# Eight tiles finished by VectorE alone, with the gate stores, a weight load, an activation table and two presums moved

## The chip, the cores and the metric

The kernel runs on one core of one Trainium2 chip. The metric is device time in microseconds (us) from launch to the last write, on that core; the figure of a kernel is the median of its runs. The core has five engines with a queue of instructions each: TensorE (PE; its weight loads are shown as PEld), VectorE (DVE), ScalarE (ACT), GpSimd (POOL) and SyncE (SP, used here only to issue transfers). They meet through semaphores. Transfers are issued by SP, ScalarE or GpSimd and carried by 16 DMA engines.

## The reference, cut to what matters

One encoder layer on 1024 tokens of width 1024: three mixers side by side, an output projection, then a mixture of 32 experts of which each token uses two, then a last norm. The change lies in the end of the experts and in the last norm:

```python
# h: the normed rows (1024 x 1024); each token has 2 experts and 2 gates
def expert_block(args):
    tok, wt, e = args
    xb = h_pad[tok]
    yb = (jax.nn.silu(xb @ w1[e]) * (xb @ w3[e])) @ w2[e]
    return yb * wt[:, None].astype(yb.dtype)
...
x = x + (sum over a token's two experts of gate * expert(h))
return rmsnorm(x, norm_f_g)     # x * rsqrt(mean(x * x) + 1e-6) * g
```

All of it is float32.

## The kernel before, in words

All the code named here is in one function, `experts_and_sum` (from L2345). Each engine has a program of its own, written out by hand in the order in which it runs; there is no scheduler. What sets the order between engines is the semaphores.

**Experts.** Each expert n (0 to 31) has one block of 128 row slots. GpSimd gathers its rows (L2583), TensorE turns them and multiplies by w1 and w3. To keep float32 accuracy in three fast passes, ScalarE rounds each piece of the weights (`split`, L2700, eight pieces of 128 x 1024 for an expert) and VectorE takes the rest (L2803, a subtraction of two tensors in SBUF). Then ScalarE and VectorE form the activation, TensorE turns it (L2643) and multiplies by w2 (L2652, "down"). ScalarE copies half of the down result and VectorE the other half into `yo`, and ScalarE issues the store of the 128 x 1024 rows (512 KB) to DRAM (L2756). The weights of expert n + 2 are loaded by SP (L2341, 2 MB each for w1, w3, w2) as soon as the room of expert n is free: w1 and w3 after the splits of n (`low`), w2 after the down product of n (`down_done`).

**Gates of the last two experts.** Experts 30 and 31 (`LAST`) are not stored. Their rows stay in SBUF as a rounded and a rest part (`yh`, `yl`), scaled by their gates, and reach the token tiles by a product with a 0/1 matrix (`own_rows`, L2662). Their gates go through DRAM: VectorE computes `eg` for all tokens while it works on expert 28 (`gates_of_last`, L2868), ScalarE issues eight stores to `slot_gates` behind the row store of expert 28 (L2757 to L2761), and GpSimd reads them back by slot (L2588).

**Gathering.** Once the row stores of all experts up to 29 have landed (`stored`, two semaphores), GpSimd gathers for each of the 8 token tiles its two expert rows (L2603, 16 gathers of 512 KB, tile by tile). They land in room that the weights leave free, so some of them wait for `low` or `down_done` of the last experts too.

**Sum and norm.** For tiles 0 to 6 VectorE adds the two gathered rows times their gates into the residual x2 (`add`, L2893: tile 0 beside expert 30, tiles 1 to 3 beside expert 31, tiles 4 to 6 behind it). TensorE computes the own rows of each tile into one of three PSUM areas in turn, and VectorE adds that to x2 (L3018). Tile 7 is summed on TensorE as a whole: residual and gathered rows times a diagonal of gates (`gathered_rows`, L2676 and L2678), then its own rows, in a PSUM area of its own (`ph2`). The tiles are finished in the order 0, 1, 2, 3, 7, 4, 5, 6 (`ORDER_OUT`). For each, ScalarE squares and sums the row (L2792) and takes the root (L2794), VectorE inverts it (L3008). Tiles 1, 3, 4, 5, 6 are then scaled by root and norm weights in one VectorE operation (L3012); for tiles 0, 2 and 7 (`BY_POOL`) ScalarE scales by the root (`scale_rows`, L2782) and GpSimd multiplies by the weights (L2610). SP stores each tile in that order (L2575).

**A branch.** `beyond` (L2435) reads a count from SBUF on every engine and, only if some expert has more than 128 tokens, runs extra blocks behind an `If`. Here the count is zero, but each engine passes the branch. Behind it the compiler takes ScalarE's activation table as unknown.

Of the kernel before, what the change touches and what calls it, by code (L numbers as in the profile page):

```python
# [22 lines left out]
P = 128  # L23
# [3 lines left out]
NT = L // P  # L27
# [1157 lines left out]
TILE_ORDER = [3, 4, 2, 5, 1, 6, 0, 7]  # L1185
# [751 lines left out]
EXPERTS = GROUPS * PER_GROUP  # L1937
# [406 lines left out]
def experts_and_sum(nc, A, S, sem, w_in, out):  # L2344
# [3 lines left out]
    with ctx:  # L2348
# [33 lines left out]
        y_in = [sem(f"z_y_in{t}", True) for t in range(NT)]  # L2382
        diag_ready, z_full, summed, root_ready, inverted = (sem(f"z_{n}") for n in ("diag", "full", "summed", "root", "inverted"))
        scaled, normed, normed_pool, out_stored = (sem(f"z_{n}") for n in ("scaled", "normed", "normed_pool", "out_stored"))
        eps_ready = sem("z_eps_ready")
        BY_POOL = (0, 2, 7)
        x_in, x_used = S.x_in, sem("e_x_used")
# [168 lines left out]
        with nc.Block() as block:  # L2556
            @block.sync
            def _(e):
# [3 lines left out]
                for n in range(EXPERTS - 2):  # L2562
                    for k, (done, count) in enumerate(((low, n * PIECES + RING), (low, n * PIECES + PIECES),
                                                       (down_done, n + 1))):
                        e.wait_ge(done, count)
                        load_matrix(e, A, room, k, n % 2, n + 2, w_in[n % 2][k])
                e.wait_ge(low, LAST[1] * PIECES + PIECES)
                e.dma_start(gb, A["norm_f_g"].to_broadcast([P, D])).then_inc(gb_in, 16)
# [44 lines left out]
            def _(e):  # L2613
# [65 lines left out]

                e.wait_ge(rows_ready, 1)  # L2680
                for i, t in enumerate(ORDER_OUT):
                    if t == 2:
                        e.wait_ge(y_in[NT - 1], 32)
                        e.wait_ge(diag_ready, 1)
                        gathered_rows(0)
                    if t == NT - 1:
                        gathered_rows(1)
                    elif t >= 3:
                        e.wait_ge(summed, t - 2)
# [7 lines left out]
            def _(e):  # L2697
# [11 lines left out]
                def expert(j, n, half_n, next_half):  # L2709
# [46 lines left out]
                    e.dma_start(S.ys[ds(n, 1), :, :].rearrange("o p d -> (o p) d"), yo[j][:, :]).then_inc(stored[j], 16)  # L2756
                    if n == EXPERTS - 4:  # L2757
                        e.wait_ge(eg_ready, 1)
                        for t in range(NT):
                            e.dma_start(S.slot_gates[TILE_ORDER[t] * P:(TILE_ORDER[t] + 1) * P, :], eg[:, t, :]  # L2760
                                        ).then_inc(eg_stored, 16)  # L2761

# [11 lines left out]
                run_experts(e, expert)  # L2774
                e.wait_ge(eps_ready, 1)
                e.activation(rs[:, 0:1], eps[:, :], ACT.Sqrt)
                beyond_scalar(e)

# [420 lines left out]
```

## Time and profile before

| what | us |
|---|---|
| median of 3 runs | 1720.89 (1718.04 to 1722.92) |
| the profiled execution: its own time | 1717.17 |
| its span in the profile | 1715.2 |
| TensorE busy | 1613.3 (94% of the span) |
| VectorE busy | 1126.1 (66%) |
| ScalarE busy | 831.9 (48%) |
| GpSimd busy | 277.4 (16%) |
| chain that ended last: TensorE's share | 34% |

Times in the rows below are microseconds from the start of the span. Busy shares say which engine has most work on the whole; they don't say what the last 100 us wait for. For that one reads the chain of waits (followed back from the last instruction), then the timeline of each engine there: a row gives start, duration, engine, line and operation, and in square brackets how long the engine sat idle before it and who ended that. Queue entries such as ACTq or SPq are the issuing of a transfer, not the transfer.

### The profile page before, as it was taken

Reading aid. Unit: us, or ns where it says so; the run is one execution under the profiler, and the core shown is the slowest. Engines: PE = TensorE matmul, PEld = TensorE weight load, DVE = VectorE, ACT = ScalarE, POOL = GpSimd, SP = SyncE. Lnnn points to the kernel's source line nnn. Section 1 sums busy time; section 2 is a strip of 40 time slices with the busy share of each in tenths; the row PEclk is TensorE's granted clock in tenths of the full one; section 3 lists DMA queues with packets and bytes.
Section 4 is the critical chain, followed back from the end, with each engine's and each line's share of the span. In section 5 each row is a group of like instructions: output and inputs, shape, how many; then the busy total and the mean of one; then the engine's idle time right before and its main releaser. Section 6 shows DMA issues by size and latency. Waiting matters only on the chain. (4 is left out here: it accounts for less than half of the span.)

```text
span 1715.2 us, 44769 instructions
## 1 busy us (share of the span) xinstructions
PE 1613.3 (94%) x19118; PEld 1232.3 (72%) x19118; DVE 1126.1 (66%) x1824; ACT 831.9 (48%) x1355; POOL 277.4 (16%) x262
## 2 busy tenths in 40 slices
PE   6999999998999699999977996999999999999996
PEld 4767777787664599999976885667766776676663
DVE  5558889865666356676666655656665666567677
ACT  5346666622443345445443224555555555456544
POOL 0020000001000245455520001001000100011042
PEclk9999999999999799999988997999999999999998
DMA  5223546335234245565543247999999999999974
GB/s 190 78 98 103 148 116 164 105 117 196 74 111 187 82 160 182 173 197 164 189 150 120 74 160 305 380 368 382 389 389 375 379 389 382 387 375 376 384 238 188
DMA packets 160370, 386.91 MB, mean 226 GB/s; under 512 B 68903, under 2 KB 116391, under 8 KB 145800
## 3 DMA queue, kind: packets, MB, share of 16 engines
q1 hardware_dynamic: 146520, 340.28, 54.6%
q0 software_dynamic: 8272, 29.50, 4.4%
q10 hardware_dynamic: 5472, 15.74, 2.3%
q8 instruction: 64, 1.05, 0.2%
q14 instruction: 42, 0.34, 0.1%
HBM read 294.77 MB, written 55.06 MB: 204 GB/s over the span
## 5 line engine op out<-in xcount | busy, mean ns | idle before, releaser
L2803 DVE TENSOR_TENSOR e_rl<-proj,e_rh 128x1024 fp32r<-128x1024 f32 x256 | 306.6, 1223 | 116.1 <-ACT e_rh L2700 115.2
L2700 ACT ACTIVATE e_rh<-proj 128x1024 fp32r<-128x1024 f32 x256 | 263.0, 1057 | 63.9 <-PE e_ph L52 53.4
L2652 PE MATMUL e_py<-mix,proj 128*128 128x512 f32 x512 | 225.0, 592 | 0.7 <-issue 0.7
L52 PE MATMUL e_ph<-e_rh,e_xh 128*128 128x512 f32 x512 | 219.6, 429 | 5.3 <-DVE e_xl L2810 2.9
L52 PE MATMUL e_ph<-e_rh,e_xl 128*128 128x512 f32 x512 | 201.6, 394 | 0.0
L52 PE MATMUL e_ph<-e_rl,e_xh 128*128 128x512 f32 x512 | 200.6, 392 | 0.0
L52 PE MATMUL a_b<-a_xh,a_wh 128*128 128x512 f32 x432 | 176.9, 410 | 0.5 <-DVE a_wl L597 0.5
L2652 PEld LDWEIGHTS e_py<-mix,proj 128*128 128x128 f32 x512 | 97.0, 190 | 110.7 <-issue 108.1
L52 PE MATMUL a_b<-a_xh,a_wl 128*128 128x512 f32 x432 | 169.3, 392 | 0.0
L52 PE MATMUL a_b<-a_xl,a_wh 128*128 128x512 f32 x432 | 169.0, 391 | 0.0
L2583 POOL DMA_INDIRECT proj<-h_rows,ids x32 | 60.5, 1890 | 507.5 <-ACTq L2704 501.2
L52 PEld LDWEIGHTS e_ph<-e_rh,e_xh 128*128 128x128 f32 x512 | 97.4, 190 | 32.0 <-issue 9.7
L1848 ACT ACTIVATE s_th<-s_lv 128x512 f32<-128x512 f32 x128 | 69.9, 599 | 103.0 <-PE s_lv L1595 89.6
L52 PEld LDWEIGHTS e_ph<-e_rl,e_xh 128*128 128x128 f32 x512 | 97.0, 190 | 24.7 <-issue 7.4
L52 PEld LDWEIGHTS e_ph<-e_rh,e_xl 128*128 128x128 f32 x512 | 96.7, 189 | 21.6
L52 PEld LDWEIGHTS a_b<-a_xh,a_wh 128*128 128x128 f32 x432 | 81.6, 189 | 37.9 <-issue 21.9
L1717 DVE TENSOR_TENSOR s_xx<-s_lv,s_eyes 128x256 f32<-128x256 f32 x160 | 63.0, 420 | 53.6 <-PE s_lv L1575 45.7
L52 PEld LDWEIGHTS a_b<-a_xl,a_wh 128*128 128x128 f32 x432 | 81.7, 189 | 17.8 <-issue 2.2
L52 PEld LDWEIGHTS a_b<-a_xh,a_wl 128*128 128x128 f32 x432 | 81.5, 189 | 17.8
L2754 ACT ACTIVATE e_yo<-e_py 128x512 f32<-128x512 f32 x30 | 17.9, 598 | 144.8 <-PE e_py L2652 144.8
L2993 DVE COPY e_yo<-e_py 128x512 f32<-128x512 f32 x30 | 20.8, 692 | 91.6 <-PE e_py L2652 91.6
L1913 POOL TENSOR_TENSOR s_al<-proj 128x512 f32<-128x512 f32 x64 | 79.9, 1278 | 0.0
(440 smaller groups left out, 3285.7 us busy)
## 6 DMA issues: line engine op xcount, KB each, us to landing
proj<-in_moe_w SPq DMA_DIRECT2D x64, 2048.0 KB, 16.1
mix<-in_moe_w SPq DMA_DIRECT2D x32, 2048.0 KB, 9.8
proj<-scan_operands SPq DMA_DIRECT2D x64, 320.0 KB, 4.1
expert_rows<-e_yo ACTq DMA_DIRECT2D x30, 512.0 KB, 11.9
proj<-in_w_in SPq DMA_DIRECT2D x27, 512.0 KB, 4.0
proj<-proj SPq DMA_DIRECT2D x16, 768.0 KB, 4.0
s_rec<-proj SPq DMA_DIRECT2D x16, 768.0 KB, 5.4
scan_operands<-late SPq DMA_DIRECT2D x40, 256.0 KB, 2.6
```

The lines of the kernel that those rows point to most:

```text
L52: m = e.matmul(out, lhs[a], rhs[b], start=first and n == 0, stop=last and n == 2)
L1717: e.tensor_tensor(xx[:, g, :, :, :].rearrange("p b q c -> p b (q c)"), lv[g][:, :, 0:2 * CH], eyes[:, :, :].rearrange("p (b q) c -> p b (q ...
L1848: e.activation(th[:, g, :, :, :, :].rearrange("p b k q c -> p b (k q c)"), both[g], ACT.Copy).then_inc(th_kept, 1)
L1913: e.tensor_tensor(al[:, l - 1, :, :], ab, bcast(level[:, l, :], 2 * HU), ALU.mult).then_inc(al_ready, 1)
L2583: e.indirect_dma_start(xg[n % 2], None, S.h2d, bass.IndirectOffsetOnAxis(ap=S.ids[:, n:n + 1], axis=0)).then_inc(x_in[n % 2], 16)
L2652: m = e.matmul(py[h][:, :], at[:, k, :], w2[j][:, k, h * HALF:(h + 1) * HALF], start=(k == 0), stop=(k == KF - 1))
L2700: e.activation(rh[s % RING][:, :], piece(j, s), ACT.Copy).then_inc(high, 1)
L2754: e.activation(yo[j][:, 0:HALF], py[0][:, :], ACT.Copy).then_inc(y_kept, 1)
L2803: e.tensor_tensor(rl[s % RING][:, :], piece(j, s), rh[s % RING][:, :].bitcast(F32), ALU.subtract).then_inc(low, 1)
L2993: e.tensor_copy(yo[j][:, HALF:D], py[1][:, :]).then_inc(y_kept, 1)
```

## The change

Five edits, all in the last four experts and behind them:

1. The eight stores to `slot_gates` move from ScalarE's program (behind the row store of expert 28) to SP's, behind the load of w3 for expert 30 and ahead of the load of w2 for expert 30.
2. SP's last weight load (w2 of expert 31) waits, besides `down_done`, until the row store of expert 29 has landed.
3. TensorE's two `gathered_rows` (six products of tile 7) move to the head of the sum, before the own rows of tile 0; their wait for the last gather moves along.
4. `BY_POOL` is empty: VectorE does L3012 for all eight tiles; ScalarE's three scalings and GpSimd's three products are gone.
5. On ScalarE the root of `eps`, which brings in the table of the square root, moves behind the branch.

```diff
-        BY_POOL = (0, 2, 7)
+        BY_POOL = ()
...
                         e.wait_ge(done, count)
+                        if n == EXPERTS - 3 and k == 2:
+                            e.wait_ge(stored[1], (NP - 1) * 16 + 16)
                         load_matrix(e, A, room, k, n % 2, n + 2, w_in[n % 2][k])
+                        if n == EXPERTS - 4 and k == 1:
+                            e.wait_ge(eg_ready, 1)
+                            for t in range(NT):
+                                e.dma_start(S.slot_gates[TILE_ORDER[t] * P:(TILE_ORDER[t] + 1) * P, :], eg[:, t, :]
+                                            ).then_inc(eg_stored, 16)
...
                 e.wait_ge(rows_ready, 1)
+                e.wait_ge(y_in[NT - 1], 32)
+                e.wait_ge(diag_ready, 1)
+                for h in range(2):
+                    gathered_rows(h)
                 for i, t in enumerate(ORDER_OUT):
-                    if t == 2:
-                        e.wait_ge(y_in[NT - 1], 32)
-                        e.wait_ge(diag_ready, 1)
-                        gathered_rows(0)
-                    if t == NT - 1:
-                        gathered_rows(1)
-                    elif t >= 3:
+                    if 3 <= t < NT - 1:
                         e.wait_ge(summed, t - 2)
...
-                    if n == EXPERTS - 4:
-                        e.wait_ge(eg_ready, 1)
-                        for t in range(NT):
-                            e.dma_start(S.slot_gates[TILE_ORDER[t] * P:(TILE_ORDER[t] + 1) * P, :], eg[:, t, :]
-                                        ).then_inc(eg_stored, 16)
...
                 e.wait_ge(eps_ready, 1)
+                beyond_scalar(e)
                 e.activation(rs[:, 0:1], eps[:, :], ACT.Sqrt)
-                beyond_scalar(e)
```

VectorE's program at the end, as one piece of the difference: `proj` holds the rows of x2, `z_rs` the roots, `e_py`, `e_tp`, `e_pa` are the PSUM areas of the own rows.

```order
 L3018 TENSOR_TENSOR proj<-e_py,proj 128x1024
 L3008 RECIPROCAL z_rs<-z_rs 128x1
+L3012 SCALAR_TENSOR_TENSOR proj<-proj,z_rs 128x1024
 L3018 TENSOR_TENSOR proj<-e_tp,proj 128x1024
 L3008 RECIPROCAL z_rs<-z_rs 128x1
 L3012 SCALAR_TENSOR_TENSOR proj<-proj,z_rs 128x1024
 L3008 RECIPROCAL z_rs<-z_rs 128x1
+L3012 SCALAR_TENSOR_TENSOR proj<-proj,z_rs 128x1024
 L3018 TENSOR_TENSOR proj<-e_pa,proj 128x1024
```

The two added rows are the scaling of tiles 0 and 2; a third one, of tile 7, stands further down in the same way, and nothing else of VectorE's program moves.

ScalarE's program at the same place, before: `over` is the count that the branch reads, `z_ss` the sums of squares.

```order
L2776 ACT_TABLE_LOAD
L2776 ACTIVATE z_rs<-z_eps 128x1
L2437 TENSOR_LOAD over
...
L2438 UNCONDITIONAL_BRANCH
L2792 ACT_TABLE_LOAD
L2792 ACTIVATE proj,z_ss<-proj 128x1024
L2794 ACT_TABLE_LOAD
L2794 ACTIVATE z_rs<-z_ss,z_eps 128x1
L2792 ACTIVATE proj,z_ss<-proj 128x1024
```

And after:

```order
L2438 UNCONDITIONAL_BRANCH
L2777 ACT_TABLE_LOAD
L2777 ACTIVATE z_rs<-z_eps 128x1
L2792 ACTIVATE proj,z_ss<-proj 128x1024
L2794 ACTIVATE z_rs<-z_ss,z_eps 128x1
L2792 ACTIVATE proj,z_ss<-proj 128x1024
L2794 ACTIVATE z_rs<-z_ss,z_eps 128x1
```

The table load stands behind the branch, once, and the two loads inside the first square and root are gone.

TensorE's program behind the branch, before: `e_xh`, `e_xl`, `e_rh`, `e_rl` are the four parts of the own rows, `z_diag` the diagonal of gates.

```order
L2438 UNCONDITIONAL_BRANCH
L2662 MATMUL e_tp<-e_xh,z_rows_10044 128x512
...
L2662 MATMUL e_pa<-e_rl,z_rows_10045 128x512
L2676 MATMUL e_ph<-proj,ident 128x512
L2678 MATMUL e_ph<-proj,z_diag 128x512 x2
L2662 MATMUL e_py<-e_xh,z_rows_10044 128x512
```

And after:

```order
L2438 UNCONDITIONAL_BRANCH
L2683 MATMUL e_ph<-proj,ident 128x512
L2685 MATMUL e_ph<-proj,z_diag 128x512 x2
L2683 MATMUL e_ph<-proj,ident 128x512
L2685 MATMUL e_ph<-proj,z_diag 128x512 x2
L2669 MATMUL e_tp<-e_xh,z_rows_10044 128x512
```

All six products of tile 7 now stand ahead of every own row, and so does their wait for the last gather.

## Rows read from the trace of the kernel before

**Rows 1.** The chain of waits, expert 29 to the sum: start us, us, what

```profile
1640.48 9.74 DMA expert_rows<-e_yo
...
1675.87 9.03 DMA proj<-expert_rows,place
...
1689.43 1.90 PE e_py L2662 x8
```

**Rows 2.** Timeline of ScalarE, experts 28 to 30: start, us, engine, line, [idle before]

```profile
1617.43 0.60 ACT L2754 ACTIVATE e_yo<-e_py 128x512 f32<-128x512 f32 x1 [4.83 <-PE e_py L2652]
...
1618.54 4.56 ACTq L2760 DMA_DIRECT2D slot_gates<-z_eg  x8
1623.14 2.00 ACT L2700 ACTIVATE e_rh<-proj 128x1024 fp32r<-128x1024 f32 x2 [5.11 <-PE e_ph L52]
...
1639.76 0.60 ACT L2754 ACTIVATE e_yo<-e_py 128x512 f32<-128x512 f32 x1 [4.82 <-PE e_py L2652]
...
1659.00 1.27 ACT L2749 ACTIVATE e_xh<-e_py,z_gs 128x512 fp32r<-128x512 f32 x2 [4.89 <-PE e_py L2652]
```

**Rows 3.** Timeline of VectorE, gates of the last two experts

```profile
1608.88 0.18 DVE L2873 TENSOR_TENSOR z_eg<-z_eg 128x16 f32<-128x16 f32 x1
```

**Rows 4.** One stretch: busy by engine, then granted clock, DMA share, GB/s

```profile
1638.00:1640.00 2.00, 2.00 (x7) 0.98 (x6) 0.24 (x1) 0.24 (x1) 0.00 (x0) 1.00 0.00 0
```

**Rows 5.** The eight output stores (L2575): time to landing

```profile
DMA to landing us min/median/max: 2.6/3.6/4.1
```

**Rows 6.** The 16 gathers by line: duration ns min/median/max, first and last start

```profile
L2603 POOL DMA_INDIRECT proj<-expert_rows,place x12: 937/1028/5012, 1651.1 to 1675.9; - x12
L2603 POOL DMA_INDIRECT mix<-expert_rows,place x4: 967/1053/1056, 1668.9 to 1672.9; - x4
...
DMA to landing us min/median/max: 4.3/7.4/9.9
```

**Rows 7.** Timeline of GpSimd and of VectorE beside the gathers

```profile
1641.93 0.95 POOL L2588 DMA_INDIRECT z_gs<-slot_gates,ids  x1 [37.70 <-DMA slot_gates<-z_eg]
...
1653.69 5.01 POOL L2603 DMA_INDIRECT proj<-expert_rows,place  x1 [0.30 <-issue]
...
1646.01 2.44 DVE L2803 TENSOR_TENSOR e_rl<-proj,e_rh 128x1024 fp32r<-128x1024 f32 x2
...
1653.27 4.63 DVE L2803 TENSOR_TENSOR e_rl<-proj,e_rh 128x1024 fp32r<-128x1024 f32 x4
...
1662.80 1.23 DVE L2803 TENSOR_TENSOR e_rl<-proj,e_rh 128x1024 fp32r<-128x1024 f32 x1 [0.16 <-ACT e_rh L2700]
...
1667.75 5.36 DVE L2893 SCALAR_TENSOR_TENSOR proj<-proj,z_gate 128x1024 f32<-128x1024 f32 x4
```

**Rows 8.** Timeline of VectorE, the last adds, sums and scalings

```profile
1677.90 2.63 DVE L2893 SCALAR_TENSOR_TENSOR proj<-proj,z_gate 128x1024 f32<-128x1024 f32 x2
...
1687.61 1.23 DVE L3018 TENSOR_TENSOR proj<-e_tp,proj 128x1024 f32<-128x1024 f32 x1 [1.64 <-issue]
1688.75 1.22 DVE L3018 TENSOR_TENSOR proj<-e_pa,proj 128x1024 f32<-128x1024 f32 x1
...
1704.58 1.28 DVE L3012 SCALAR_TENSOR_TENSOR proj<-proj,z_rs 128x1024 f32<-128x1024 f32 x1
...
1706.03 3.30 DVE L3012 SCALAR_TENSOR_TENSOR proj<-proj,z_rs 128x1024 f32<-128x1024 f32 x1
...
1709.50 1.28 DVE L3012 SCALAR_TENSOR_TENSOR proj<-proj,z_rs 128x1024 f32<-128x1024 f32 x1
```

**Rows 9.** Timeline of ScalarE, the squares and roots

```profile
1688.91 1.28 ACT L2792 ACT_TABLE_LOAD   x1 [10.20 <-DVE proj L3018]
...
1693.08 1.06 ACT L2792 ACTIVATE proj<-proj 128x1024 f32<-128x1024 f32 x1
...
1694.67 1.06 ACT L2792 ACTIVATE proj<-proj 128x1024 f32<-128x1024 f32 x1
```

**Rows 10.** Timeline of TensorE, the first product of tile 7

```profile
1684.94 1.12 PE L2676 MATMUL e_ph<-proj,ident 128*128 128x512 f32 x2 [3.86 <-DMA proj<-expert_rows,place]
```

## The prediction

> **What bounds the kernel now.** I read the chain of waits first, because it tells which engine's work ended last, stage by stage. Up to the row store of expert 29 the chain runs on TensorE, with one gap behind expert 28. From there to the sum it is not TensorE's: the store of expert 29 takes 9.74 us to land, then come the 16 gathers one behind the other, the last of them lands 9.03 us after its issue at 1675.87, and only then the presums of tile 7 begin [rows 1]. The last pieces of the chain are VectorE's sums and scalings [rows 8]. So three stages, three different bounds, and the timelines of the engines show each.
>
> The gap: the down results of experts 28, 29 and 30 reach ScalarE at 1617.43, 1639.76 and 1659.00 [rows 2]. Expert 29 takes 22.33 us, expert 30 takes 19.24. In the longer one ScalarE issues the eight gate stores for 4.56 us while TensorE waits for its splits; the next split starts at 1623.14 [rows 2].
>
> The gathers: GpSimd needs 1.03 us for one (median of twelve) and 0.30 to the next, some 1.3 us each, but one took 5.01 us [rows 6, 7]. It started at 1653.69, under a run of four splits of VectorE that began at 1653.27 and lasted 4.63, and ended 0.80 us behind that run [rows 7]. A gather that meets a running split waits for its end and 0.8 us more. A gather beside the adds (two SBUF inputs too, but the other operation) does not: the four on `mix` between 1668.9 and 1672.9 took 967 to 1056 ns, while adds ran from 1667.75 for 5.36 us [rows 6, 7].
>
> The end: VectorE's first sum starts at 1687.61, its last scaling ends at 1709.50 + 1.28 = 1710.78, together 23.17 us, and the span ends 4.4 us later [rows 8].
>
> **The change part by part.** Sums are made against the profiled execution (1717.17 us, span 1715.2), which lies 3.7 below the median of 1720.89; I carry the differences over to the median.
>
> *Gate stores.* Off ScalarE, expert 29 should take what expert 30 takes: 22.33 - 19.24 = **-3.1 us** for all of TensorE's work behind it. On SP the eight issues stand between the loads of w3 and w2 for expert 30. The w3 load needs a split that VectorE does ahead of the gates, so SP then waits for the gates at 1609.06 [rows 3] and issues for some 4.56 us, until 1613.6. Next on SP is the w2 load, which needs the down product at 1617.43: 3.8 us of cover. Should the cover be gone, three weight loads would start late by what is missing; their experts use them a whole expert later, so the first microseconds would still cost nothing. The stores now leave 9.5 us earlier than before (1623.1). That matters too: GpSimd reads the gates ahead of the gathers and waited for the stores until 1641.93 [rows 7], which would be too late for what follows.
>
> *The last weight load.* Shifted by 3.1, the store of expert 29 goes at 1637.4. Before, the w2 load stood right ahead of it; otherwise the DMA engines were idle then (share 0.00 from 1638 to 1640) [rows 4]. With the load behind it the store has the nearest cost in the output stores of the same size: 2.6 to 4.1 us, median 3.6 [rows 5]. The other end is 9.74. I take 3.6, because the queues were empty: landing at 1641.0, first gather at 1641.9 (before: 1650.22, then 1651.1). The load itself starts 4 us later than it would; its first user is the down product of expert 31, more than an expert later, so this costs nothing, and some 15 us more would be needed before it did.
>
> *Gathers.* By the same shift the splits beside them run at 1642.9 to 1645.4 (two), 1650.2 to 1654.8 (four) and 1658.3 to 1660.9 (two apart, the last of which is 1662.80 before) [rows 7]. Counting from 1641.9 with 1.3 us each: the second gather is held to 1646.1, the sixth to 1655.6, the ninth to 1660.3, the tenth to 1661.7, then six free ones; the last is issued at 1668.5. The waits for room are met by then. Landing costs 7.4 (median) to 9.03 us [rows 1, 6]: **1675.9 to 1677.5** in place of 1684.9.
>
> *Presums at the head.* TensorE is through with the last expert shortly ahead of VectorE's last adds (1677.90 - 3.1 = 1674.8 [rows 8]) and now waits there for the last gather. Its six presums took 4.53 us after an idle of 3.86 (1684.90 to 1689.43), an own tile 1.90 [rows 1, 10]; I take both prices, since the idle time will be alike. Tile 2 is then ready 4.53 + 3 x 1.90 = 10.2 us behind the last landing, 1686.1 to 1687.7.
>
> *VectorE at the end.* Its last adds stand behind the last down result: 1677.90 - 3.1 = 1674.8, and the first sum follows 9.71 us later, branch included, at 1684.5 [rows 8]. From there the list is seven sums at 1.14 (1687.61 to 1688.75) and eight times invert and scale at 1.45 (1704.58 to 1706.03): 19.6 us, in place of 23.17 [rows 8]: **-3.6 us**. This counts the three added scalings at 1.3 each as work of VectorE; they are paid by the waits that vanish: for presums ahead of tile 2, for two table loads, and for GpSimd's product, which held a scaling of 1.28 for 3.30 [rows 8]. Tile 7's scaling reads PSUM, which no row shows; a sum that reads PSUM takes 1.22 and a scaling in SBUF 1.28, so I take 1.28, and it could be 0.1 off either way. For VectorE not to wait, tile 2 must be ready at 1684.5 + 2.3 = 1686.8. By the landing that costs 0 to 0.9; I take **+0.5**.
>
> *ScalarE.* Without three scalings its pitch is 1.59 a tile (1693.08 to 1694.67), 12.7 for eight, so it stays ahead of VectorE's 19.6 [rows 9]. The table is now loaded behind the branch while it waits; two loads of 1.28 leave the path [rows 9]. Had they stayed, the first root would come at 1689.8 for a scaling due at 1687.9; that 1.9 is inside the 3.6.
>
> *Stores.* The last four tiles were finished close together and their stores queued; now they come 1.45 us apart. The last landing goes from the upper end (4.1) to the median (3.6): **-0.5** [rows 5], bounds 0 and -1.5.
>
> Sum: -3.1 - 3.6 - 0.5 = -7.2 without the landing's cost, and with its +0.5 **-6.7 us**: a span of 1708.5, 1710.5 for the profiled execution, and 1720.9 - 6.7 = **1714.2** for the median.
>
> **The rivals.** *The store lands no faster* (other traffic, not the load, held it). First gather at 1648.0, held at 1650.6 and 1658.5; last one at 1672.4, landed about 1680.6, 4 us past the point where VectorE waits: -7.2 + 4.1 = -3.1, 1717.8. For it: DMA engines are busy again from 1640 on; against: they were idle just before [rows 4].
>
> *The stall behind expert 28 stays*, because its splits wait for weights or because SP's queue is late. Then only the end gains: -3.6, 1717.3. Against it: the split waited for ScalarE's own queue [rows 2].
>
> *The gathers do not move at all* while the presums do: last landing 1684.9, tile 2 at 1695.1, 8.3 us late: -7.2 + 8.3 = +1.1, 1722.0.
>
> *Slower: the adds hold the gathers.* The gathers now run beside VectorE's adds for tiles 1 to 3, from 1664.7 to 1672.7. If an add held a gather as a split does, the thirteenth would end at 1673.5, the fifteenth at 1681.0 behind the next adds, the last be issued at 1681.3 and land at about 1689.5; TensorE stands in front of all own rows until then, 12.9 us past 1676.6. That gives -7.2 + 12.9 = +5.7, 1726.6; from a landing at 1683.8 on the change loses, and from 1689 on by more than 0.3%. The rows speak against it (967 to 1056 ns beside adds) [rows 6]. The Trainium skill, page "SBUF — State Buffer", section "Who interferes with whom", states it as a rule: a VectorE instruction with two inputs in SBUF contends with a GpSimd instruction that reads SBUF, and the one that comes second is blocked until the first ends. The trace agrees for the subtraction of the splits and disagrees for the add, so I give it little.
>
> **How the numbers follow.** About 0.3% (5.2 us) is what a measurement of this kernel can tell from no change. Forecast 0.68, own range 1712.0 to 1716.5 (store lands at 2.6 and last store at -1.5; or everything 2 us later); some six sevenths of it lie beyond 5.2 us. Store no faster 0.14; stall stays 0.08; gathers don't move 0.05; adds hold gathers 0.05. Faster 0.58; within 0.3%: 0.10 + 0.14 + 0.08 + 0.05 = 0.37; slower 0.05. The range for 8 in 10 takes in the first two rivals: 1711.5 to 1718.5.
>
> **What would show it.** Right: expert 29 at about 19.2 us; the row store of expert 29 landing in about 3.6 us and the first gather near 1642; a second, a sixth and a ninth gather of 2 to 5 us beside splits, none beside adds; the last landing near 1677 and TensorE idle some 3 us before the presums; VectorE from its first sum to its last scaling without a wait of note in about 19.6 us; no table load behind 1685. Wrong: VectorE waiting for TensorE in its first three sums (gathers late), a gather of several us beside L2893, or an expert 30 or 31 that waits for weights.

## The result, and the profile after

The changed kernel takes 1711.98 us (median of five runs, 1708.65 to 1715.13) against 1720.89 us before (five runs, 1718.04 to 1727.33): ratio 0.9942, interval 0.9925 to 0.996. Measured again beside the experiments, the same code gave 1711.51 against 1720.1, ratio 0.995 (0.9933 to 0.9968). So it is 8.6 to 10 us faster. The forecast was 6.7 us; by the first ratio the time is 1710.9, below the low end of the range (1711.5); the median of 1711.98 itself lies just above that end.

The single profiles mislead here. The trace of after has a span of 1713.3 us and that of before 1715.2: 1.9 us apart. After's profiled execution (1715.13) is the slowest of its five runs; before's (1717.17) is faster than any of its timed ones (1718.04 and up). And over all traces of this study the time up to expert 0's first row gather varies from 1040.3 to 1044.8 us, although no edit touches any instruction ahead of it. So I count from that gather to the end of the span, below called the **rest**: 673.05 in the trace of before (1715.2 - 1042.15), 669.24 in that of after (1713.3 - 1044.06), 673.61 and 665.56 in second traces of the same two codes.

ScalarE of after, experts 28 and 29 (timeline: start us, us, engine, line, [idle before]), to be held against [rows 2]:

```profile
1619.40 0.60 ACT L2759 ACTIVATE e_yo<-e_py 128x512 f32<-128x512 f32 x1 [4.83 <-PE e_py L2659]
1620.12 0.34 ACTq L2761 DMA_DIRECT2D expert_rows<-e_yo  x1
1620.78 1.06 ACT L2705 ACTIVATE e_rh<-proj 128x1024 fp32r<-128x1024 f32 x1 [0.79 <-PE e_ph L52]
...
1638.62 0.60 ACT L2759 ACTIVATE e_yo<-e_py 128x512 f32<-128x512 f32 x1 [4.83 <-PE e_py L2659]
```

The split follows the row store at once, where before the eight issues stood between them for 4.56 us. Expert 29 takes 19.22 us instead of 22.33.

GpSimd of after, gates and gathers, and VectorE beside them; before's are [rows 7]:

```profile
1625.89 1.84 POOL L2595 DMA_INDIRECT z_gs<-slot_gates,ids  x1 [19.70 <-DMA slot_gates<-z_eg]
...
1646.01 0.94 POOL L2610 DMA_INDIRECT proj<-expert_rows,place  x1 [17.02 <-DMA expert_rows<-e_yo]
...
1652.38 5.22 POOL L2610 DMA_INDIRECT proj<-expert_rows,place  x1 [0.30 <-issue]
...
1667.77 0.97 POOL L2610 DMA_INDIRECT mix<-expert_rows,place  x1 [0.30 <-issue]
...
1670.40 1.05 POOL L2610 DMA_INDIRECT proj<-expert_rows,place  x1 [0.30 <-issue]
...
1652.16 4.62 DVE L2803 TENSOR_TENSOR e_rl<-proj,e_rh 128x1024 fp32r<-128x1024 f32 x4
...
1666.65 8.07 DVE L2893 SCALAR_TENSOR_TENSOR proj<-proj,z_gate 128x1024 f32<-128x1024 f32 x6
```

The gates are read 16 us earlier. One gather still waits 5.22 us under the run of four splits; beside the six adds (8.07 us) gathers take 0.97 to 1.05. That looks like no hold at all, and is one; the experiment with gaps shows why it is so short.

The end of the chain of waits of after (start us, us, what), against [rows 1]:

```profile
1668.27 7.11 PE e_py L2659 x16
1675.37 3.46 issue
1678.83 2.04 PE e_ph L2683 x2
1680.88 3.41 PE e_ph L2685 x4
1684.29 1.05 PE e_ph L2683 x2
1685.34 1.72 PE e_ph L2685 x4
1687.05 1.83 PE e_tp L2669 x8
1688.88 1.81 PE e_pa L2669 x8
1690.69 1.83 PE e_py L2669 x8
1692.52 0.02 issue
1692.54 1.22 DVE proj L3018
```

TensorE stands 3.46 us in front of tile 7's presums, until the last gather (issued at 1670.40) has landed. Then the first half of them takes 5.45 us (2.04 + 3.41) and the second half 2.77. VectorE waits in front of each of the next three own tiles:

```profile
1688.99 1.22 DVE L3018 TENSOR_TENSOR proj<-e_tp,proj 128x1024 f32<-128x1024 f32 x1 [4.12 <-PE e_tp L2669]
1690.73 1.23 DVE L3018 TENSOR_TENSOR proj<-e_pa,proj 128x1024 f32<-128x1024 f32 x1 [0.52 <-PE e_pa L2669]
...
1708.60 1.29 DVE L3012 SCALAR_TENSOR_TENSOR proj<-proj,z_rs 128x1024 f32<-128x1024 f32 x1
```

And the same place by stretches (busy by engine PE, PEld, DVE, ACT, POOL, then granted clock, DMA share, GB/s):

```profile
1680.00:1682.00 2.00, 2.00 (x4) 0.83 (x3) 1.93 (x2) 0.00 (x0) 0.00 (x0) 0.50 0.00 0
...
1686.00:1688.00 2.00, 2.00 (x8) 1.32 (x7) 0.00 (x0) 0.00 (x0) 0.00 (x0) 1.00 0.01 4
```

The granted clock behind the idle time is 0.50, the 1.2 GHz level, and 1.00 again from 1686 on. So this trace shows a gain of only 3.8 to 4.4 us in the rest, with 5.2 us of VectorE's idle time in it (4.12 + 0.52 + 0.59), of which 1.65 stand in the second trace too. The second trace of the same code shows neither; TensorE's presums in it, then VectorE's sums:

```profile
1675.43 1.10 PE L2683 MATMUL e_ph<-proj,ident 128*128 128x512 f32 x2 [0.75 <-issue]
1676.36 1.88 PE L2685 MATMUL e_ph<-proj,z_diag 128*128 128x512 f32 x4
...
1685.82 1.23 DVE L3018 TENSOR_TENSOR proj<-e_tp,proj 128x1024 f32<-128x1024 f32 x1 [1.65 <-issue]
1704.13 1.28 DVE L3012 SCALAR_TENSOR_TENSOR proj<-proj,z_rs 128x1024 f32<-128x1024 f32 x1
```

TensorE waits 0.75 us, both halves run at full clock, VectorE doesn't wait for TensorE in its sums, and from its first sum to the end of its last scaling it needs 1705.41 - 1685.82 = 19.59 us. Its rest is 665.56, 7.5 to 8.0 us less than before's.

What the runs gave, "rest" and the others from one trace each, in us; gathers, first sum and last scaling are counted from the same landmark, "tail" is from the last scaling to the end:

| kernel | ratio to before (interval) | rest | last gather issued | first sum | last scaling ends | tail |
|---|---|---|---|---|---|---|
| before | 1 | 673.05 | 633.72 | 645.46 | 668.63 | 4.42 |
| before, again | 0.9998 (0.9988 to 1.0009) | 673.61 | 633.68 | 645.71 | 667.78 | 5.83 |
| after | 0.9942 (0.9925 to 0.996) | 669.24 | 626.34 | 644.93 | 665.83 | 3.41 |
| after, again | 0.995 (0.9933 to 0.9968) | 665.56 | 623.74 | 642.48 | 662.07 | 3.49 |
| only edits 4, 5 | 0.9972 (0.9957 to 0.9986) | 668.36 | 632.91 | 644.95 | 665.32 | 3.04 |
| edit 1 undone | 0.9961 (0.9947 to 0.9976) | 668.1 | 626.71 | 645.46 | 665.06 | 3.04 |
| edit 2 undone | 0.9972 (0.996 to 0.9984) | 672.67 | 630.71 | 648.36 | 669.25 | 3.42 |
| edit 3 undone | 0.9959 (0.9944 to 0.9975) | 667.03 | 625.84 | 641.94 | 663.64 | 3.39 |
| gaps between splits | 0.993 (0.9914 to 0.9945) | 664.77 | 620.51 | 641.74 | 661.34 | 3.43 |
| presums behind tile 2 | 0.9935 (0.9919 to 0.9952) | 664.82 | 621.84 | 641.82 | 661.42 | 3.40 |

### The profile page after: what moved, and what is told of

The parts are those of the page before. It is cut to its first block and busy times, and to the rows that moved or that the text cites. A ratio compares the mean times of both kernels' runs of the same rounds, so it can differ in the third digit from the quotient of the medians.

```text
span 1713.3 us, 44768 instructions
## 1 busy us (share of the span) xinstructions
PE 1614.6 (94%) x19118; PEld 1234.5 (72%) x19118; DVE 1127.6 (66%) x1827; ACT 826.5 (48%) x1350; POOL 270.3 (16%) x259
## 3 DMA queue, kind: packets, MB, share of 16 engines
q8 instruction: 64, 1.05, 0.2%
## 6 DMA issues: line engine op xcount, KB each, us to landing
expert_rows<-e_yo ACTq DMA_DIRECT2D x30, 512.0 KB, 11.9
```

## The experiments

**The two kernels again**, unchanged, beside the first experiments.

> The kernel before once more, for a second trace. In its first trace the span from the first row gather of expert 0 to the end is 673.1 us, in the first trace of the change 669.2: only 3.8 less, while the medians differ by 8.9. Theory 'the front scatters': all code ahead of the experts is the same in both, and its length differs from run to run by some us; then this trace again shows 673 us from the first gather on, and the time before it (1042.2 in the first trace) moves by 1 to 5 us. Rival 'the end of the kernel before scatters': its chain through store, gathers and presums is at times longer than in the first trace; then the front is 1042 to 1044 again and the part behind it is over 675. Ratio to the kernel before 1.000 in both.

> The change once more, for a second trace. Theory 'the front scatters': from the first row gather of expert 0 to the end 669 us again, TensorE's presums at the head take 8.2 us again and VectorE waits some 5 us in its first three sums; ratio to the kernel before 0.9977 (669.2 - 673.1 = -3.8 us) with the scatter of the front on top, 0.995 to 1.000. Rival 'the end of the kernel before scatters': ratio 0.994 again, as first measured.

Measured: 1720.28 and 1711.51 us (before's runs of that set: 1720.1). The difference in time repeats. Neither theory held as it stood: the front did move (1044.79 and 1043.34 up to the landmark, 1042.15 and 1044.06 in the first traces) and before's rest did not, but the two traces of after differ by 3.7 us in the rest. Why they do shows in the rows of the second one. GpSimd, then VectorE:

```profile
1651.55 1.95 POOL L2610 DMA_INDIRECT proj<-expert_rows,place  x1 [0.30 <-issue]
1653.80 1.97 POOL L2610 DMA_INDIRECT proj<-expert_rows,place  x1 [0.30 <-issue]
...
1651.47 4.62 DVE L2803 TENSOR_TENSOR e_rl<-proj,e_rh 128x1024 fp32r<-128x1024 f32 x4
```

The same run of four splits. In the first trace a gather began 0.22 us behind the run's start (1652.38 and 1652.16) and was held to 0.82 us past its end. Here one began 0.08 us behind it, was held by the first split alone, and the next one by the third alone. Over the twelve traces with this run as it stands (drains put aside), eight have a gather that began 0.21 to 1.07 us behind the run's start: all eight were held to 0.80 to 0.83 past its end. Four have one that began 0.08 or 0.09 behind: all four were held by one split. Of the six traces with both edit 1 and edit 2, two are of the first kind and four of the second.

**Gaps between the splits.** A drain between the splits that VectorE does beside expert 30, so that they no longer stand back to back:

```diff
                     ahead(0)
+                    if n == LAST[0]:
+                        d()
                     ahead(1)
...
                         ahead(s)
+                        if n == LAST[0]:
+                            d()
```

> The change with a drain of VectorE between its splits beside expert 30 (four in a row and two in a row, otherwise back to back). Theory 'a gather can only begin between two splits, and where it came some 0.2 us behind the first of a run, it waited for the whole run (5.2 us), where it came 0.1 us behind, for one (1.95)': with gaps every gather gets through behind one split, no gather takes over 2.1 us, the last one is issued 623.7 or earlier behind the first row gather, TensorE waits under 1 us for it, the part from the first row gather to the end is 665.6 us in every trace. Rival 'the gap of a drain is too short, or something else holds the gather': one gather of 5 us again and 669.

Measured: 1709.12 us, ratio 0.993. VectorE, then GpSimd:

```profile
1649.07 5.16 DVE L2803 TENSOR_TENSOR e_rl<-proj,e_rh 128x1024 fp32r<-128x1024 f32 x4
...
1651.51 0.94 POOL L2610 DMA_INDIRECT proj<-expert_rows,place  x1 [0.30 <-issue]
1652.75 0.98 POOL L2610 DMA_INDIRECT proj<-expert_rows,place  x1 [0.30 <-issue]
```

The run takes 5.16 us instead of 4.62, some 0.18 more for each split, and no gather beside it waits: 0.94 to 1.01 us. Only the first gather, under the splits ahead of it, takes 1.74. The last one is issued 3.2 to 5.8 us earlier than in the two traces of after, TensorE does not wait for it at all, and the rest is 664.77. With the same drains in a second kernel (both improvements, below) the longest gather takes 2.01 us. So it is the splits standing back to back, not their number or length, that hold a gather for 5 us. The ratio's interval overlaps with that of the change, so that this version is ahead of the change is likely but not shown.

VectorE's adds say the same, once one looks at where gathers end and not at how long they take. A gather and an add of before (GpSimd, then VectorE):

```profile
1674.22 1.34 POOL L2603 DMA_INDIRECT proj<-expert_rows,place  x1 [0.30 <-issue]
...
1673.47 2.64 DVE L2893 SCALAR_TENSOR_TENSOR proj<-proj,z_gate 128x1024 f32<-128x1024 f32 x2 [0.36 <-DMA proj<-expert_rows,place]
```

An add takes 1.28 us, so the first of the two ends at 1674.75, and the gather ends at 1675.56, 0.81 us later. Over all 14 traces 67 gathers began 0.72 to 1.20 us behind the start of an add, and all of them ended 0.81 to 0.86 us past its end. So an add holds a gather too, but only one add does: the kernel has a drain behind each add, they come 1.36 us apart, and a gather of 1.05 with the 0.30 to the next falls into step with them. Four gathers began 0.06 us behind an add and were not held. No run has the adds without their drains.

**Edit 3 undone** (the presums at their old places).

```diff
-                e.wait_ge(y_in[NT - 1], 32)
-                e.wait_ge(diag_ready, 1)
-                for h in range(2):
-                    gathered_rows(h)
                 for i, t in enumerate(ORDER_OUT):
+                    if t == 2:
+                        e.wait_ge(y_in[NT - 1], 32)
+                        e.wait_ge(diag_ready, 1)
+                        gathered_rows(0)
+                    if t == NT - 1:
+                        gathered_rows(1)
-                    if 3 <= t < NT - 1:
+                    elif t >= 3:
```

> The change with TensorE's presums put back between the own rows (before tile 2 and before tile 7). Theory 'the prediction counted one of two halves': both halves at the head take 8.2 us (4.5 and 2.8 behind a wait, where the prediction took 4.5 for both), and VectorE waits 4.1 + 0.5 + 0.6 us for the first three tiles. Put back, VectorE's first sum follows its last add by 1.7 us, it has no wait of note to the end, and the part from the first row gather to the end is 3.7 us shorter than in the change, 665.5. Rival 'the last gather is what VectorE waits for, the place does not matter': the part stays at 669, within 1 us.

Measured: 1712.8 us, ratio 0.9959. In this trace a gather is held 5.22 us, as in the first of after, but the rest is 667.03, between the 665.5 of the theory and the 669 of its rival: the first two own tiles no longer stand behind the last landing, and VectorE starts without a wait. The gap only moves. TensorE now runs out of PSUM areas and waits for VectorE's first sum, then works at the lower clock, and VectorE's fifth sum waits for it. TensorE and VectorE, then the clock:

```profile
1685.99 0.80 PE L2669 MATMUL e_tp<-e_xh,z_rows 128*128 128x512 f32 x1 [3.41 <-DVE proj L3020]
...
1695.69 1.23 DVE L3020 TENSOR_TENSOR proj<-e_pa,proj 128x1024 f32<-128x1024 f32 x1 [2.02 <-PE e_pa L2669]
```

```profile
1686.00:1688.00 2.00, 2.00 (x5) 1.61 (x6) 2.00 (x2) 1.83 (x4) 0.00 (x0) 0.50 0.03 8
```

**Presums behind tile 2**, both halves, where TensorE has to wait for VectorE anyway:

```diff
-                e.wait_ge(y_in[NT - 1], 32)
-                e.wait_ge(diag_ready, 1)
-                for h in range(2):
-                    gathered_rows(h)
                 for i, t in enumerate(ORDER_OUT):
+                    if t == 3:
+                        e.wait_ge(y_in[NT - 1], 32)
+                        e.wait_ge(diag_ready, 1)
+                        for h in range(2):
+                            gathered_rows(h)
```

> The change with both presums of tile 7 between the own rows of tile 2 and those of tile 3, where TensorE has to wait for VectorE's first sum anyway. From the first row gather of expert 0 to the end the change took 669.2 us in one trace (last gather issued 626.3 behind that first gather; TensorE idle 3.5 us, presums 8.2 us, VectorE waits 5.2 us) and 665.6 in the other (last gather issued 623.7, presums 5.2 us, no waits). Theory 'TensorE's standing still costs the difference, by the wait and by the clock that it comes back with': here TensorE never stands still for more than a microsecond, the granted clock stays at full speed, VectorE has no wait behind its first sum, and the part is 665.6 whether the last gather is early or late. Rival 'the late gathers cost by themselves': 665.6 only with early gathers, 668 to 669 with late ones.

Measured: 1710.09 us, ratio 0.9935. The presums fill that wait, run at full clock (2.57 us a half), and no sum waits for TensorE. The rest is 664.82, but its gathers slipped through the splits as in the second trace of after; only a run of this order with late gathers tells what the place is worth, and one follows.

**Edit 2 undone**, with the presums at the head and then with the presums behind tile 2:

```diff
-                        if n == EXPERTS - 3 and k == 2:
-                            e.wait_ge(stored[1], (NP - 1) * 16 + 16)
```

> The change without edit 2: the last load of w2 goes with the down product of expert 29, ahead of that expert's row store, as before. Theory 'the load holds the store': the store lands in about 9.7 us instead of 5.0 to 5.8, the first gather is issued 605.9 us behind the first row gather of expert 0 instead of 601.1 to 602.0, the last one 2.5 to 4 us later, TensorE stands still for it and VectorE waits: 670 us from the first row gather on, 4.5 more than the change at its best. Rival 'other traffic holds the store': landing within 1 us of the change's and no change in time.

> Presums between tiles 2 and 3, and edit 2 undone (the last load of w2 ahead of the row store of expert 29). With the presums at the head this undoing cost 3.4 to 7.1 us (672.7 against 669.2 and 665.6), as the last gather landed at 638.3 behind the first row gather. Theory 'the load's wait pays only because the presums stand ahead of the own rows': here TensorE does tiles 0 to 2 first, has the presums done by 644, and tile 3 ready by 646, when VectorE comes to it: 664.8 to 665.8. Rival 'the late gathers cost anyway': 668 or more.

Measured: 1717.01 (ratio 0.9972) and 1711.77 (0.9952, interval 0.9936 to 0.9967). In both the row store of expert 29 is slow again: it lands in 10.5 us in the first of them, and the first gather of the two comes at 606.67 and 606.48 from the landmark, the last at 630.71 and 630.47. With the presums at the head TensorE idles and VectorE waits for it:

```profile
1681.05 2.05 PE L2681 MATMUL e_ph<-proj,ident 128*128 128x512 f32 x2 [7.04 <-issue]
...
1691.09 1.23 DVE L3016 TENSOR_TENSOR proj<-e_tp,proj 128x1024 f32<-128x1024 f32 x1 [7.58 <-PE e_tp L2667]
```

With the presums behind tile 2 the same late gathers cost nothing: no sum waits for TensorE, rest 665.4. So in these traces edit 2 is worth 3.4 to 7.1 us of the rest (672.67 against 669.24 and 665.56), but only because edit 3 puts all of TensorE behind the last gather. The timed difference of the first run (4.3 us from before) is larger than its trace's (0.4 to 0.9); that is open.

**Edit 1 undone** (the gate stores back on ScalarE).

```diff
                         load_matrix(e, A, room, k, n % 2, n + 2, w_in[n % 2][k])
-                        if n == EXPERTS - 4 and k == 1:
-                            e.wait_ge(eg_ready, 1)
-                            for t in range(NT):
-                                e.dma_start(S.slot_gates[TILE_ORDER[t] * P:(TILE_ORDER[t] + 1) * P, :], eg[:, t, :]
-                                            ).then_inc(eg_stored, 16)
...
                     e.dma_start(S.ys[ds(n, 1), :, :].rearrange("o p d -> (o p) d"), yo[j][:, :]).then_inc(stored[j], 16)
+                    if n == EXPERTS - 4:
+                        e.wait_ge(eg_ready, 1)
+                        for t in range(NT):
+                            e.dma_start(S.slot_gates[TILE_ORDER[t] * P:(TILE_ORDER[t] + 1) * P, :], eg[:, t, :]
+                                        ).then_inc(eg_stored, 16)
```

> The change without edit 1: the eight gate stores on ScalarE again, behind the row store of expert 28. Theory 'the stores cost expert 29 its stall and nothing else': expert 29 takes 22.3 us again (19.2 in the change), all behind it comes 3.1 us later, 668.7 us from the first row gather to the end where gathers are early and 672.3 where they are late. Rival 'the small stores cost the DMA engines more than the stall, wherever they are issued': under 1 us of difference, expert 29 at 19.2 to 20 us.

Measured: 1714.3 us, ratio 0.9961. Expert 29 takes 22.45 us again, so the 3.1 us are ScalarE's issues. The rest is 668.1, though a gather is held for 5.22 us in this trace, for which the theory had 672.3: TensorE comes 3.1 us later and finds the last gather landed. So edit 1 is worth 2.5 us of the rest against the second trace of after (665.56), and nothing against the first (669.24), where TensorE comes early and waits. And a thing that edit 1 costs came to light. Stretches of this kernel, and the landing of its row store of expert 29:

```profile
1638.00:1640.00 2.00, 2.00 (x7) 0.95 (x5) 0.00 (x0) 0.00 (x0) 0.00 (x0) 1.00 0.00 0
```

```profile
DMA to landing us min/median/max: 2.8/2.8/2.8
```

The same of after:

```profile
1620.00:1622.00 2.00, 2.00 (x11) 1.61 (x10) 0.21 (x2) 1.06 (x1) 0.00 (x0) 1.00 0.92 67
...
1638.00:1640.00 2.00, 2.00 (x9) 1.50 (x8) 0.69 (x1) 0.60 (x1) 0.00 (x0) 1.00 1.05 451
```

```profile
DMA to landing us min/median/max: 5.8/5.8/5.8
```

With the stores on ScalarE the store of expert 29 meets idle DMA engines and lands in 2.8 us. With them on SP it meets the tail of expert 31's weight loads and needs 5.8 (4.5 to 6.2 over the eight traces with edits 1 and 2). In after the DMA engines are 92% busy from 1620 to 1622 but move only 67 GB/s. Of the 300 packets there 292 are under 512 B: the gate stores', which now stand on SP's queue (q1) ahead of those loads. They are not the whole of it: from 1622 to 1624 none of them is left and it is 57 GB/s still; only from 1626 on is it 412. The queue q1 from 1616 to 1646, packets, MB and share, first of before and then of after:

```profile
q1 hardware_dynamic: 573, 8.34, 76.7%
```

```profile
q1 hardware_dynamic: 1687, 7.73, 71.5%
```

Three times the packets for fewer bytes; as many have left ScalarE's queue (q10: 1308 before, 288 after). Landing times of the three loads (L2341, issued between 1617 and 1628), with edit 1 undone and then in after:

```profile
DMA to landing us min/median/max: 8.8/11.9/13.9
```

```profile
DMA to landing us min/median/max: 12.6/19.2/19.7
```

In the ten traces with edit 1 the three land in 12.3 to 20.1 us, in the four without it in 8.7 to 14.1. The last of them is issued 4 us sooner behind the landmark in after (580.5 against 584.5) and still lands later (600.2 against 596.4). The first gather starts at 601.99 with edit 1 undone and at 600.0 to 602.5 in the eight traces with edits 1 and 2: what the row store gains by going 3.1 us earlier is lost to the slower landing. The gain of edit 1 is TensorE's alone. That the stores hold the loads because they stand ahead of them on one queue is how I read these rows; it is not shown, as no run separates queue from time of issue, and why the loads stay slow behind the stores' last packets is open. The Trainium skill, page "DMA: Bandwidth & Descriptors", section "Issuing engines are not separate DMA queues", says that spreading transfers over issuing engines saves only the sequencer's time of issuing them, as all run on the same 16 DMA engines. Here the move did more than save issuing time (the loads' median went from 11.9 to 19.2 us); whether the queue did it or the earlier time, no run here shows.

**The end alone**: edits 4 and 5 on the kernel before.

```diff
-        BY_POOL = (0, 2, 7)
+        BY_POOL = ()
...
-                e.activation(rs[:, 0:1], eps[:, :], ACT.Sqrt)
                 beyond_scalar(e)
+                e.activation(rs[:, 0:1], eps[:, :], ACT.Sqrt)
```

> The kernel before with edits 4 and 5 alone: all eight tiles scaled by VectorE, the table loaded behind the branch. Theory 'the end gains by itself': behind the third sum (which still waits for the last gather, at 1691.4 in the first trace of before) VectorE needs 1.1 + 8 x 1.45 + 4 x 1.14 = 17.4 us to its last scaling in place of 19.4, so -2.0 us, and -1 of the last stores: the part from the first gather to the end 670 us. Rival 'GpSimd's products were off the path': 673, no change.

Measured: 1716.06 us, ratio 0.9972; rest 668.36, so 4.7 to 5.3 us less than before. That is more than the forecast had for the whole end (3.6 + 0.5). VectorE's list, from its first sum to the end of its last scaling, shortens from 23.17 and 22.07 to 20.4 us (one wait of 0.69 left), and the tail from 4.42 and 5.83 to 3.04.

**Edit 4 undone and edit 5 undone**, each on the version with the presums behind tile 2, so that no late gather disturbs:

```diff
-        BY_POOL = ()
+        BY_POOL = (0, 2, 7)
```

> Presums between tiles 2 and 3, and edit 4 undone: ScalarE scales tiles 0, 2 and 7 by the root and GpSimd multiplies them by the weights. Theory 'the shared scaling costs more than it saves': from VectorE's third sum to its last scaling 19.4 to 19.8 us as in the two traces of before, 17.3 without; the last stores bunch: 2 to 2.5 us and 1 to 2 us, 668 to 669 from the first row gather to the end. Rival 'GpSimd takes work off the bound': 662 to 664.8.

```diff
-                beyond_scalar(e)
                 e.activation(rs[:, 0:1], eps[:, :], ACT.Sqrt)
+                beyond_scalar(e)
```

> Presums between tiles 2 and 3, and edit 5 undone: the root of eps ahead of the branch, so that two table loads of 1.28 us stand in the first square and the first root. Theory 'they are on the path': the first root comes 2.6 us later, VectorE waits some 1.9 us ahead of its first scaling and never wins it back: 666.7 from the first row gather to the end. Rival 'ScalarE is ahead of VectorE by more than that': 664.8.

Measured: 1713.55 (ratio 0.9954, 0.9938 to 0.9969) and 1711.27 (0.9948, 0.9933 to 0.9963). Without edit 4 VectorE's list takes 19.51 us, as long as the 19.60 with it, though VectorE has three scalings fewer: beside GpSimd's products three of the others take 1.58 to 2.17 us in place of 1.28, two of them here (VectorE, GpSimd):

```profile
1694.62 1.75 DVE L3013 SCALAR_TENSOR_TENSOR proj<-proj,z_rs 128x1024 f32<-128x1024 f32 x1
...
1703.00 2.17 DVE L3013 SCALAR_TENSOR_TENSOR proj<-proj,z_rs 128x1024 f32<-128x1024 f32 x1
...
1701.19 2.89 POOL L2617 TENSOR_TENSOR proj<-proj 128x1024 f32<-128x1024 f32 x1 [1.83 <-ACT proj L2783]
```

But the last stores bunch up behind them (2.6/3.6/5.5 us to landing) and the tail is 6.53 instead of 3.40: edit 4 is worth 3.1 us, all of it in the stores. The other 0.65 of the difference in the rest (668.63 against 664.82) is there at the first sum already (642.57 against 641.82). The theory's 668 to 669 came true, its 2 us on VectorE's list did not. Without edit 5 both table loads come back and VectorE waits:

```profile
1683.37 1.28 ACT L2793 ACT_TABLE_LOAD   x1 [10.20 <-DVE proj L3019]
...
1685.87 1.28 ACT L2795 ACT_TABLE_LOAD   x1
...
1687.49 0.16 DVE L3009 RECIPROCAL z_rs<-z_rs 128x1 f32<-128x1 f32 x1 [1.93 <-ACT z_rs L2795]
```

The rest is 666.78, 2.0 us more, as the theory had it. The intervals of these two ratios overlap with that of presums behind tile 2, so both readings rest on the traces and not on the times.

**Both improvements together** (presums behind tile 2 and gaps between splits).

> Both mends at once: presums between the own rows of tiles 2 and 3, and a drain of VectorE between its splits beside expert 30. Either alone gave 664.8 us from the first row gather of expert 0 to the end, with VectorE waiting for nothing behind its first sum. Theory 'behind the first sum VectorE's own list is the bound': nothing is left for the second mend, 664.8 again within 0.5 us, ratio 0.993. Rival 'each mend removes a part of its own': 663 or less.

Measured: 1711.6 us, ratio 0.9938 (0.9923 to 0.9954), rest 665.69. In these traces they don't add up (664.77 and 664.82 alone): no sum waits for TensorE with either, so there is nothing left for the other to win, as the theory said. Its 664.8 within 0.5 us was missed by 0.9, and that is there at the first sum already (642.65 against 641.74 and 641.82); the rival's 663 is further off.

## Why the prediction was right and where it was wrong

**Which steps put the time below the range.** Two terms missed in the same direction: -0.5 for the last stores, which were -0.9 to -2.4, and +0.5 for the landing, which is 0 where the sixth gather slips in. With them the second trace gains 0.8 to 1.3 us more than the 6.7 forecast, and the timed runs 1.9 to 3.3 more; the rest of it stays open (below). A third step, the price of a landing that comes late, was wrong the other way.

**Held.** The bounds of the three stages. Expert 29 at 19.22 us, -3.1. VectorE's list of 19.6 us from the first sum to the last scaling (19.59 in the second trace). Two table loads at 1.9 (1.93). The rival that would have made it slower fell: no gather took several us beside the adds (0.97 to 1.05 beside six of them).

**Right without its reason: the adds.** "A gather beside the adds does not" wait was read from durations, and the same trace contradicts it: an add holds a gather to 0.81 us past its own end, as a split does. So the trace agrees for the add too with the rule that the prediction quotes, where it saw a disagreement. What kept the rival's price away are the drains between the adds, which neither the prediction nor the rival counted; without them, by the run of splits, the gathers might have been held for the whole run.

**Failed: the term of +0.5 for the landing of the last gather.** It joined the landing, the presums and the own tiles; the first two were wrong. (a) "Its six presums took 4.53 us" took one half for both: the trace lists a float32 product as two records, and the rows from 1684.90 to 1689.43 were three products. In them the clock fell late, too (granted 1.00 from 1684 to 1686, 0.50 from 1686 to 1688), so that after's first half cost 5.45 us behind a like idle. Both halves take 5.2 us at full clock, 8.2 where the first runs at the lower one; from TensorE's start to tile 2 it is 10.9 or 13.7 us, not 10.2. (b) "The sixth [gather] to 1655.6" took as certain what 0.1 us decides: by its own count the sixth began 0.1 us behind the run. Where the gather is held by the whole run, TensorE waits 3.46 us, its clock falls, and the term is 3.7 (669.24 - 665.56). Where it slips in, the term is 0. In the first trace the last landing was where the forecast had it, by luck: the first gather came 2.2 us late, and the second took 0.95 us where the forecast had it held for 2.9 by a run of two, so that the sixth began as forecast.

**Failed: "I take 3.6, because the queues were empty"** for the row store of expert 29. They were empty before; edit 1 itself made them busy. It landed in 5.0 and 5.8 us. That moved the first gather by 1.4 to 2.2 us and, in the first trace, not the last one (626.34 from the landmark, as forecast). With it fell part of the sentence that the gate stores on SP cost nothing: the issues are hidden, the packets are not.

**Failed: -0.5 for the last stores.** The tail went from 4.42 and 5.83 to 3.41 and 3.49: -0.9 to -2.4. The output stores land in 2.6/2.6/3.0 (least, median, most) instead of [rows 5], since they come one at a time; the median of before was itself made by bunching (2.6 again with edits 4 and 5 alone, 3.6 with edit 4 undone). The whole end is 23.1 us from the first sum on in the second trace (665.56 - 642.48), and was 27.6: -4.5, where the forecast had -4.1.

**Together.** -3.1 for expert 29 and -4.7 to -5.3 for the end (measured alone) make -7.8 to -8.4, and the second trace has -7.5 to -8.0, with nothing for the landing. The timed difference is 8.6 to 10 us, with intervals from 5.5 to 12.9 us. The last 1 to 2 us I can't place, and more where a run falls into the held case (3.8 to 4.4 in the rest): they may be the first part of the program, which varies by more than that without any edit in it. How often a run of after falls into the held case isn't settled either; there are two traces of it, one of each kind.

**Edit by edit.** Edit 1 gives TensorE 3.1 us, lengthens the landing of expert 29's store by 2.2 to 3.0, and is worth 2.5 us of the rest where the gathers slip in and nothing where one is held. Edits 4 and 5 carry half of the timed gain, and nearly two thirds of the rest's in the second trace. Edit 3 shows no gain of its own that these intervals could tell (1711.51 with it, 1712.8 without, in one set): at the head the presums hang everything on the last gather, at their old places TensorE stands as long (3.41 us) for VectorE's first sum; between tiles 2 and 3 neither happens, and by one trace (rest 665.4) edit 2 is then not needed.

## What to carry to other kernels

Before you trust the difference of two spans, count both from a landmark behind the part that the edits leave alone, and take a second trace of the same code. Put work that waits for a late transfer where its engine has to wait anyway, not at the head of a list that others feed on. When small stores move to another queue, ask which transfers now come behind them there, not only how long the issues take. To see whether one engine holds another, compare where their instructions end: a hold that is as long as the usual pitch doesn't show in the durations.

## What the runs showed of the hardware

A gather of GpSimd that begins while VectorE works on a 128x1024 instruction with two inputs in SBUF ends 0.80 to 0.86 us past the end of it, be it a subtraction or an add (67 gathers beside adds). If further ones follow back to back (four splits 1.13 us apart), it ends that much past the end of the run (8 of 12 traces, up to 5.22 us); with a drain between them, or 1.21 us apart, one instruction holds it and the next doesn't. Four gathers that began 0.06 us behind an add were not held. A start within 0.09 us of the run's start counted as free of the rest: 1.95 us instead of 5.22 (4 of 12). The Trainium skill, page "SBUF — State Buffer", section "Who interferes with whom", has the pair of ports locked for the length of one instruction, and takes `tensor_tensor` (inferred) as one that leaves descriptor generation alone. Here a `tensor_tensor` holds the gathers, and a run of four back to back holds them for four.

TensorE's clock fell to 0.50 behind an idle of 3.46 and of 3.41 us and stayed at 1.00 behind 0.75; half of the presums (three products, six records) took 5.45 us behind 3.46 and 2.6 behind 0.75.
